# First feed-forward linear of the first layer in two passes over the tokens, one of them inside the expert picks

### Which function is being tuned?

```python
# end of the first block: product-key experts, 8 heads x 16 picks = 128 picks a token
a = einsum('cd,ced->ce', xb, u_tab[expert])          # one dot product a token and pick
w = gate * gelu(a)
h = h + einsum('ce,ced->cd', w, v_tab[expert])       # weighted sum of rows of v

# start of layer 0 of the second block (D_FF = 2816)
x = x + 0.5 * swiglu(rms_norm_2(x, ffn1_norm[l]), ffn1_w13[l], ffn1_w2[l])
def swiglu(h, w13, w2):
    a, g = jnp.split(h @ w13, 2, axis=-1)
    return (jax.nn.silu(a) * g) @ w2
```

### What does the change do?

The last block's picks are 384 to 511. From pick 376 on, TensorE does between two mixes a share of the up linear of layer 0 for tokens 0 to 255: 44 x 8 steps of three matmuls over 128 picks. Its operands are made beside picks 320 to 351, its weights are loaded and split once more, and its gated products go to a buffer of their own. The rows that occupied the space of these operands and of the weights drop out: 11 row buffers from pick 304, seven from pick 350, eight from pick 448. ScalarE makes its diagonals one at a time from pick 352. After the picks, the linear is done for tokens 256 to 511 with 256 columns, the weights loaded again; VectorE takes the low half of every fourth weight tile there. Loops over the two layers are unrolled.

```diff
+FORE = T // 2
+FORE_FROM, FORE_PICKS = 376, 128
+X_ROWS_TO, W_ROWS_TO = 304, 350
+def fore_step(n):
+    return min(max(n - FORE_FROM, 0), FORE_PICKS) * (2 * FF * KD) // FORE_PICKS
+def fore_end(j):
+    return FORE_FROM - 1 - (-(KD * (j + 1) * FORE_PICKS) // (2 * FF * KD))
+def fore_slot_free(n, lag):
+    return [t for t in range(2 * FF) if (fore_end(t - RING) if t >= RING else W_ROWS_TO + 6 + 2 * t) + lag == n]
...
-        row_of = FIRST_ROWS + [RING_ROWS[n % len(RING_ROWS)] for n in range(NB * PICKS - len(FIRST_ROWS))]
+        MIDDLE_ROWS = ["o0", "o1", "o2", "o3", "more", "w1", "w3", "w0", "w2", "x2", "x3"]
+        LAST_ROWS = ["o0", "o1", "o2", "o3", "x2", "x3", "late"]
+        TEMPS_FROM = 14 * WINDOW
...
+            for t in range(2 * FF):
+                load(QUERY_END + t, None, d["w8_l"][t * P:(t + 1) * P, :], KD)
...
 # GpSimd
                 fetch(n)
+                for half in range(2):
+                    for t in fore_slot_free(n, 10 + half):
+                        tile = QUERY_END + t
+                        if half == 0:
+                            gp.wait_ge(w_hi.sem, t + 1)
+                            low_half(tile % RING, tile % RAWS, KD * P // 2)
+                        else:
+                            low_half(tile % RING, tile % RAWS, KD * P, KD * P // 2).then_inc(w_split.sem, 1)
...
 # TensorE
+            def fore_up(m):
+                j, k = divmod(m, KD)
+                tile = QUERY_END + j
+                slot, out = tile % RING, score[j % 2][:, 0:FORE]
+                if k == 0:
+                    pe.wait_ge(w_split.sem, w_split.at(tile + 1, None))
...
+                pe.matmul(out, wh[:, slot, c], fore_h[:, k, :], start=k == 0, stop=False)
+                pe.matmul(out, wh[:, slot, c], fore_l[:, k, :], start=False, stop=False)
+                mm = pe.matmul(out, wl[:, slot, c], fore_h[:, k, :], start=False, stop=k == KD - 1)
...
                     mix(n)
+                    if n == FORE_FROM:
+                        fore_sums()
+                    for m in range(fore_step(n), fore_step(n + 1)):
+                        fore_up(m)
...
+                    fore = l == 0 and up == "up1"
+                    tokens = slice(FORE, T) if fore else slice(0, T)
...
-                            linear(at_, j, l, normed, None, (i * 4 + 4, i + 1))
+                            linear(at_, j, l, operand, None, (i * 4 + 4, i + 1), tokens=tokens)
...
 # ScalarE
+            def fore_rounded(t):
+                tile = QUERY_END + t
+                if t == 0:
+                    act.wait_ge(p_mixed, ROWS_W_FREE)
+                elif t >= RING:
+                    act.wait_ge(product.sem, product.at(tile + 1 - RING, None))
+                act.wait_ge(w_loaded[tile % RAWS], 16 * (tile // RAWS + 1))
+                act.activation(wh[:, tile % RING, :], raw[:, tile % RAWS, :], ACT.Copy).then_inc(w_hi.sem, 1)
...
-                elif q == WINDOWS - 1:
-                    sizes = [QUAD] * (WINDOW // QUAD - 3) + [1] * (3 * QUAD)
+                elif q >= 11:
+                    sizes = [1] * WINDOW
...
 # VectorE
                         dve.scalar_tensor_tensor(row, row, token_scale[:, tc:tc + 1], duo[tc % 2], ALU.mult, ALU.mult,
                                                  accum_out=hid[:, n:n + 1]).then_inc(p_dot, 1)
+                        for j in fore_at(n, 3):
+                            fore_gated(j)
```

More of the change, by code:

```diff
@@ L126, with fore_at @@
 END = "end"
+FORE = T // 2
[5 more added lines that the diff above has]
+    return FORE_FROM - 1 - (-(KD * (j + 1) * FORE_PICKS) // (2 * FF * KD))
+def fore_at(n, lag):
+    return [j for j in range(2 * FF) if fore_end(j) + lag == n]
+def fore_slot_free(n, lag):
+    return [t for t in range(2 * FF) if (fore_end(t - RING) if t >= RING else W_ROWS_TO + 6 + 2 * t) + lag == n]
 def done_in_layer(n):
@@ L343, in build @@
         rows_o = a("rows_o", [P, 4, 2 * D])
+        row_temps = at("row_temps", [P, 2 * D], F32, region + 45056)
+        kept_end = at("kept_end", [P, D], F32, late)
+        fore_h = at("fore_h", [P, KD, FORE], F32R, base + 4 * KD * T)
+        fore_l = at("fore_l", [P, KD, FORE], F32R, base + 4 * KD * T + 4 * KD * FORE)
+        fore_work = at("fore_work", [P, 8, FORE], F32, base + 4 * KD * T * 3 + 4 * RAWS * KD * P + 8 * RING * KD * P)
+        fore_rstd = fore_work[:, 7, :]
         rows_x = at("rows_x", [P, 4, 2 * D], F32, base + 4 * KD * T)
@@ L347, in build @@
         row_tiles = {**{f"{c}{b}": t[:, b, :] for c, t in (("o", rows_o), ("x", rows_x), ("w", rows_w)) for b in range(4)},
-                     "work": flat_row(work), "raw": flat_row(raw), "late": row_late[:], "spare": row_spare[:], "more": row_more[:]}
+                     "work": flat_row(work), "raw": flat_row(raw), "late": row_late[:], "spare": row_spare[:], "more": row_more[:], "temps": row_temps[:]}
         RING_ROWS = ["o0", "o1", "o2", "o3", "work", "more", "w1", "w3", "w0", "w2", "x0", "x1", "x2", "x3"]
         FIRST_ROWS = RING_ROWS[:6] + ["late", "spare", "raw", "w1", "w3", "x0", "x2", "w0", "w2", "x1", "x3"]
-        row_of = FIRST_ROWS + [RING_ROWS[n % len(RING_ROWS)] for n in range(NB * PICKS - len(FIRST_ROWS))]
+        MIDDLE_ROWS = ["o0", "o1", "o2", "o3", "more", "w1", "w3", "w0", "w2", "x2", "x3"]
+        LAST_ROWS = ["o0", "o1", "o2", "o3", "x2", "x3", "late"]
+        TEMPS_FROM = 14 * WINDOW
+        row_of = list(FIRST_ROWS)
+        for rows, end in ((RING_ROWS, X_ROWS_TO), (MIDDLE_ROWS, W_ROWS_TO), (LAST_ROWS, TEMPS_FROM), (LAST_ROWS + ["temps"], NB * PICKS)):
+            oldest = sorted(rows, key=lambda r: max([m for m, s in enumerate(row_of) if s == r], default=-1))
+            row_of += [oldest[m % len(rows)] for m in range(end - len(row_of))]
         row_use = [row_of[:n + 1].count(r) for n, r in enumerate(row_of)]
@@ L358, in build @@
         ROWS_W_FREE = 1 + max(n for n, r in enumerate(row_of) if r[0] == "w" and r != "work")
+        X_ROWS_FREE = 1 + max(n for n, r in enumerate(row_of) if r in ("x0", "x1", "work"))
         psum = ctx.enter_context(nc.psum_tensor("bank", [P, 8 * T], F32))
@@ L376, in build @@
         w_loaded = [sem(f"w_loaded{i}") for i in range(RAWS)]
-        w_hi = sig("w_hi", 0, 2 * FFN_HI + sum(AT_L[s].tiles for s in HI_STAGES))
+        w_hi = sig("w_hi", 2 * FF, 2 * FFN_HI + sum(AT_L[s].tiles for s in HI_STAGES))
         w_split = sig("w_split", TILES_1, TILES_L)
@@ L450, in build @@
         x_half_read = sem("x_half_read")
-        fetched = {r: sem(f"fetched_{r}") for r in FIRST_ROWS}
+        fetched = {r: sem(f"fetched_{r}") for r in FIRST_ROWS + ["temps"]}
+        fore_high = sem("fore_high")
+        fore_square = sem("fore_square")
+        fore_low = sem("fore_low")
+        fore_sum = sem("fore_sum")
+        fore_root = sem("fore_root")
+        fore_read = sem("fore_read")
+        fore_tanh = sem("fore_tanh")
+        fore_mult = sem("fore_mult")
+        fore_hi = sem("fore_hi")
+        fore_done = sem("fore_done")
+        w_low = sem("w_low")
         keys_turned = sig("keys_turned", 0, 1)
@@ L604, in _ @@
                 stage1(s, "w8_1")
-            sp.wait_ge(p_mixed, RAW_FREE)
+            sp.wait_ge(p_mixed, W_ROWS_TO - 8)
+            for t in range(2 * FF):
+                load(QUERY_END + t, None, d["w8_l"][t * P:(t + 1) * P, :], KD)
             per = {"w8_l": 0, "w2_l": 0, "w4_l": 0, "uq_l": 0, "ukv_l": 0, "uv_l": 0}
             total_rows = {"w8_l": 2 * 44 + 12 + 6 + 6 + 24 + 8, "w2_l": 16, "w4_l": 24, "uq_l": 4, "ukv_l": 1, "uv_l": 1}
-            with sp.Fori(0, DEPTH) as l:
+            for l in range(DEPTH):
+                per = dict.fromkeys(per, 0)
                 def base_row(name, r):
@@ L624, in ffn @@
                         for j in range(4):
-                            if up == "up1" and j == 2:
+                            if up == "up1" and j == 2 and l == 0:
                                 sp.wait_ge(p_mixed, NB * PICKS - 2)
@@ L667, in _, with low_half @@
             gp.wait_ge(made, 3)
-            def low_half(slot, rslot, w):
+            def low_half(slot, rslot, w, first=0):
                 step = 2 * P
-                for c0 in range(0, w, step):
+                for c0 in range(first, w, step):
                     c = slice(c0, min(c0 + step, w))
@@ L754, in _ @@
                 fetch(n)
-            gp.wait_ge(p_mixed, ROWS_W_FREE)
-            with gp.Fori(0, DEPTH) as l:
+                for half in range(2):
[6 more added lines that the diff above has]
+                            low_half(tile % RING, tile % RAWS, KD * P, KD * P // 2).then_inc(w_split.sem, 1)
+            for l in range(DEPTH):
                 def rest(tile, hi, nblk, extra=0):
@@ L771, in ffn @@
                         for j in range(4):
-                            rest(a_.tile0 + RING + j, hi + j, KD, i * 4)
+                            if l == 0 and up == "up1" and j == 3:
+                                gp.wait_ge(w_low, i + 1)
```

(106 more changed lines are left out.)

97 lines of the change are left out of this document (68 added, 29 removed).

### What does the profiler show before the change?

How to read it: one execution, slowest core, us unless ns; L and a number is a source line. 1 busy time by engine, 2 the same in 40 slices (tenths; PEclk the granted TensorE clock), 3 DMA queues, 4 the chain that set the end, 5 groups by cost and what they waited for, 6 DMA issues and landing times.

```text
span 4274.8 us, 50156 instructions
## 1 busy us (share of the span) xinstructions
PE 3978.5 (93%) x15936; PEld 2775.4 (65%) x15936; DVE 2155.4 (50%) x4180; ACT 1299.2 (30%) x2803; POOL 2261.2 (53%) x2978
## 2 busy tenths in 40 slices
PE   9999987878887777999999999999999999999998
PEld 7877633333333333688867767888888867768887
DVE  8376877767767765432155544331332165534322
ACT  3142332222222222432233433322332134323322
POOL 7646543333333333566655546666665745536664
PEclk9999999899999999999999999999999999999999
DMA  5242899999999999333312212323233312213332
GB/s 148 87 107 77 342 427 427 427 427 427 427 427 427 421 427 427 124 98 93 100 65 72 67 57 91 102 93 100 95 98 96 97 52 70 82 46 107 97 95 83
DMA packets 181079, 805.06 MB, mean 188 GB/s; under 512 B 40656, under 2 KB 43392, under 8 KB 115328
## 3 DMA queue, kind: packets, MB, share of 16 engines
q0 software_dynamic: 73728, 536.90, 29.8%
q1 hardware_dynamic: 82112, 258.86, 19.2%
q10 hardware_dynamic: 25024, 6.69, 0.8%
HBM read 796.87 MB, written 4.59 MB: 187 GB/s over the span
## 4 chain that ended last, share of the span: by engine, by line
PE 70%; DMA 17%; DVE 8%; ACT 2%; issue 1%; DVEq 1%; ACTq 0%; SPq 0%; POOLq 0%; POOL 0%
PE bank L815 19%; PE bank L817 18%; PE bank L816 18%; DMA rows_o<-in_peer_uv,of_picks_int 7%; PE bank L1213 5%; DMA rows_x<-in_peer_uv,of_picks_int 4%; DMA rows_w<-in_peer_uv,of_picks_int 3%; DMA work<-in_peer_uv,of_picks_int 3%; DVE rows_o L2510 1%; PE bank L909 1%; DVE rows_w L2510 1%; DVE rows_x L2510 1%; PE bank L1273 1%; PE bank L1405 1%; PE bank L1393 1%
## 5 line engine op out<-in xcount | busy, mean ns | idle before, releaser
L674 POOL TENSOR_TENSOR wl<-raw,wh 128x256 fp32r<-128x256 f32 (+1 forms) x1928 | 1518.7, 819 | 640.5 <-ACT wh L1822 604.7
L815 PE MATMUL bank<-xh,wh 128*128 128x512 f32 x2304 | 916.2, 398 | 0.0
L817 PE MATMUL bank<-xh,wl 128*128 128x512 f32 x2304 | 898.2, 390 | 0.0
L816 PE MATMUL bank<-xl,wh 128*128 128x512 f32 x2304 | 897.2, 389 | 0.0
L1822 ACT ACTIVATE wh<-raw 128x1024 fp32r<-128x1024 f32 x296 | 312.1, 1056 | 687.9 <-PE bank L817 558.7
L815 PEld LDWEIGHTS bank<-xh,wh 128*128 128x128 f32 x2304 | 432.5, 188 | 128.2 <-issue 34.3
L817 PEld LDWEIGHTS bank<-xh,wl 128*128 128x128 f32 x2304 | 432.4, 188 | 92.3
L816 PEld LDWEIGHTS bank<-xl,wh 128*128 128x128 f32 x2304 | 433.0, 188 | 87.4 <-issue 2.4
L2558 DVE TENSOR_TENSOR work<-bank,rstd 128x512 f32<-128x512 f32 x176 | 121.4, 692 | 537.5 <-PE bank L817 536.0
L1213 PE MATMUL bank<-rows_o,diag 128*128 128x512 f32 x592 | 294.7, 645 | 75.8 <-ACT diag L1783 75.8
L1213 PE MATMUL bank<-rows_x,diag 128*128 128x512 f32 x576 | 286.6, 645 | 65.2 <-ACT diag L1783 65.2
(11 more groups left out here) (514 smaller groups left out, 6212.3 us busy)
## 6 DMA issues: line engine op xcount, KB each, us to landing
raw<-in_w_l SPq DMA_DIRECT2D x316, 512.0 KB, 3.3
raw<-in_w_l SPq DMA_DIRECT2D x64, 448.0 KB, 3.3
raw<-in_w SPq DMA_DIRECT2D x54, 512.0 KB, 3.3
raw<-in_w_l SPq DMA_DIRECT2D x56, 256.0 KB, 2.6
raw<-in_w SPq DMA_DIRECT2D x20, 256.0 KB, 2.6
raw<-in_uq_l SPq DMA_DIRECT2D x8, 384.0 KB, 3.0
rows_o<-in_peer_uv,of_picks_int POOLq DMA_INDIRECT x148, 21.7
rows_w<-in_peer_uv,of_picks_int POOLq DMA_INDIRECT x144, 21.7
```

The source lines that it names most:

```text
L674: last = gp.tensor_tensor(wl[:, slot, c], raw[:, rslot, c], f32(wh[:, slot, c]), ALU.subtract)
L815: pe.matmul(bank[b][:], wh[:, slot, c], ah, start=k == 0, stop=False)
L816: pe.matmul(bank[b][:], wh[:, slot, c], al, start=False, stop=False)
L817: mm = pe.matmul(bank[b][:], wl[:, slot, c], ah, start=False, stop=k == last)
```

### What were the times without the change?

| what | value |
|---|---|
| median of the runs | 4,279.62 us |
| the profiled execution: its own time; its span | its time was not recorded apart, the three runs took 4,277.93, 4,279.63 and 4,279.62 us; its span was 4,274.8 us |
| TensorE busy | 3,978.5 us, 93% |
| VectorE, ScalarE, GpSimd busy | 2,155.4, 1,299.2, 2,261.2 us |
| indirect gathers (queue q0) | 536.90 MB, 29.8% of 16 engines' span |
| chain that ended last | TensorE 70%, DMA 17%, VectorE 8% |
| picks | about 484 to 1,731 us of the span |
| up linear of layer 0 | about 1,740 to 2,152 us with what stands around it |

### What was predicted before the run?

The gathers bound the picks before and TensorE would bound them after: 115 us more in the picks, 200 us less behind, 85 us gained, less 17 us for waits, giving 4,212 us, with a range of 4,170 to 4,275.

### Faster or slower?

The edit cost 0.63% of the run time.

The kernel takes 4,304.15 us (4,301.97 to 4,310.46) where it took 4,279.62 us: the ratio is 1.0063, with a 95% interval of 1.0051 to 1.0075. It is slower by 25 us; a gain of 68 us was forecast.

The account below looks back on a forecast made before the run.

Parts of the forecast that it names:

- The limit of the picks before: Picks where the change acts: the gather of expert rows sets the pace, 2.47 us a pick, leaving TensorE about 95 us unused.
- What a matmul costs: Up linear of layer 0: 389 ns for a matmul of 512 columns, an estimated 200 ns for 256 columns.
- TensorE becomes the limit of these picks: Last 128 picks: TensorE needs 220 + 211 = 431 us against 316, with the DMA engines staying below it.
- The second pass at TensorE's pace: Linear behind the picks: 211 us where it took 411; GpSimd's split stays under TensorE's 4.8 us a tile.
- The allowance of 17 us for waits: Taken off the 85 us gain for TensorE waiting on diagonals, split weights and VectorE bursts with few rows in hand.
- The row ring as the way to the other side: Picks with seven row buffers: if rows still take 21.7 us to land, 3.8 us a pick, kernel near 4,300 us.

### Why was the prediction wrong?

The main cause of the outcome is in the weights, not in TensorE's work. The first pass, which lies inside the picks of expert rows, needs 23 MB of weights a second time; they pass through two raw slots and are rounded and split on ScalarE and GpSimd beside the picks. The picks became 97 us longer, while the second pass, behind them, saved only 71 against the old linear. With 1,012 of the 1,056 matmuls inside the picks left out, the last pick still began within 2 us of where it did (1,827.1 against 1,829.1 us); in picks 376 to 447 the granted clock was then 0.85 instead of 0.94, so there some of the time set free may have gone into slower matmuls of the picks. With only the change's fewer row buffers and single diagonals, and no weights or matmuls in the picks, it began 9 us later than before. The other 88 us came with the weights and with what is made of their products, alone or together with VectorE's choice of experts; 31 of them went when the weight loads in the picks were cut to an eighth.

**The limit of the picks before: right.** The forecast said that the gathers set the pace, 2.47 us a pick, and leave TensorE some 95 us of room in 128 picks. Before the change picks 376 to 447 took 2.51 us each at 423 GB/s, with TensorE busy in 141 of 181 us, so the room was there.

**What a matmul costs: the step that failed.** The forecast took 389 ns for a matmul of 512 columns from the profile's mean length, and half of it, 200 ns, for 256 columns; hence 411 us for the old linear, 211 us for each pass, and 200 us saved behind the picks. But a matmul's length overlaps the next matmul. Start to start it is 227 ns, and 120 ns with 256 columns. The old linear took 243 us (1,737 to 1,980), not 411; the window of 412 us that seemed to confirm it held the down linear as well. The most that the second pass could give back was thus 243 - 127 = 116 us, where 200 were put down. The number could have been had from the count: 1,812 matmuls in 412 busy us are 227 ns each. The Trainium skill, in "TensorE: Matmul & The Clock Gate", section "Step-by-step: what each phase is for", says that a matmul's drain overlaps the next one's fill, so that the gap is about the number of columns in cycles, 216 ns for 512. The trace agrees in kind and is 11 ns longer.

**"TensorE becomes the limit of these picks": wrong.** The forecast was 431 us for 128 picks, of TensorE's time alone. With the right interval TensorE needs 220 + 1,056 x 0.12 = 347 us, and the DMA engines, by the forecast's own figures, 316 us of rows and 54 of weights, 370 in all: they stay the limit, and the best case is 54 us more in the picks. (The 54 us belong to 23.1 MB; the 22.5 MB written beside them would be 53.) Put together, the best case was 116 - 54 = 62 us gained, 45 with the 17 us taken off for waits. So the cost of a matmul made the forecast too high, but the sign turned on the two terms that follow. That the forecast of the picks (+115, and 17 for waits) came near the measured +97 is chance.

**The second pass at TensorE's pace: wrong.** The forecast set GpSimd's split (four pieces of 819 ns) against TensorE's 4.8 us a tile and found room. TensorE's time is 2.88 us a tile, and what counts is the turn of a raw slot: load (3.3 us over the run before), rounding 1.06, split about 2.8, together 7.2 us, with two slots 3.6 us a tile. Measured were 3.8; the 0.2 between them may be signals, which no run separates. With these loads cut to an eighth a tile took 3.1 us and the pass fell from 171.8 to 142.5 us. So about 29 of the 116 us are lost to the loads' time in the slots, and 16 more to the rest of the turn (3.1 us a tile against 2.88) and to the start of the pass.

**The allowance of 17 us for waits: too small.** Beyond the 54 us of traffic the picks lost another 43, of which 9 came with the fewer row buffers and single diagonals. The same turn is longer there: a load takes 5.0 to 8.2 us among the gathers, and the split of a tile stands behind two fetches of rows, an order that no run changed. ScalarE, in order, waits 60 us in 248 for tiles to land and keeps finished dot products from becoming diagonals. Cutting the weight loads in the picks to an eighth brought 31 us, leaving out VectorE's choice of experts for the last 96 picks 17 us, and both together with the loads of the second pass cut 77 us, the plain sum: 4,226.6 us, 52 under the kernel before. TensorE was then busy in 354 of the 362 us of picks 376 to 511: its own time is the next limit, close behind. With 62 us gained at best, the 43 us lost here and the 45 lost in the second pass make a loss of 26; 25 were measured.

**The row ring as the way to the other side: wrong as a mechanism, though the time was near.** The forecast feared that a row would still take 21.7 us from issue to landing with seven buffers, and the kernel some 4,300 us. With only the row buffers and diagonals of the change the kernel took 4,286.1 us, 8 more than before. Most of the latency was the gathers' own queue: with these fewer buffers alone the dot product of a row began 10 to 12 us after its issue (medians of the two stages), and in the changed kernel about 14. The nearness of the time is chance twice over, for the sum itself was off: it set 517 us for 136 picks against 316 us for 128. Against 336 us for 136 picks the loss is 181 us, and with 200 us saved behind and 17 for waits the kernel would have ended near 4,278 us.

What stays open: how the 31 us of the cut loads divide into traffic and into the wait for a slot, which one edit took away together; how much the reading of the products costs, for which VectorE waited on ScalarE some 68 us in picks 376 to 447 and which no run left out; and whether more raw slots, or a rounding that doesn't stand before the diagonals, would give the 62 us. Neither was tried.

### What carries over to other kernels?

Work that is moved into another stage's idle time brings its feed with it. Price first the second reading of its operands, the slots they pass through and the engines that prepare them, at the latency that they have in the new place, and only then the engine that does the work. Halving the columns of a matmul halves TensorE's time per weight tile but not the tile's load, rounding and split, so a stage that TensorE bounds can become one that its weights bound. Where instructions are pipelined, divide a stretch by the number of instructions in it, and let the stretch hold one stage only.

### What did the runs show of the hardware?

- Matmuls of 256 columns started every 120 ns, although the weight load between two of them is shown with about 0.19 us: in the timeline the loads overlap each other as well as the matmuls, so a load's shown length is no floor for the interval.
- With most matmuls gone from the picks, the granted clock of picks 376 to 447 was 0.85 of 2.4 GHz, where it was 0.94 with them (means over its two levels, 1.2 and 2.4 GHz): TensorE's clock was higher with the added work, while the time of the stretch hardly changed (245.7 and 247.9 us).
- Gathers and weight loads together came to about 427 GB/s in the full stretches (1,700 to 1,730 us after), which is what the gathers alone had before; the single load of 512 KB went from 3.3 to between 5.0 and 8.2 us.
